# One 512-column matmul in place of two 256-column ones in 18 of the 32 groups of the experts' first product

## The chip, the cores and the metric

The kernel runs on one core of one Trainium2 chip. The metric is the device time of one execution in microseconds (us), given as the median of several runs. Five engines work side by side and meet at semaphores: TensorE (PE in the profile, its weight loads PEld), VectorE (DVE), ScalarE (ACT), GpSimd (POOL) and SyncE (SP, which here only issues DMAs).

## What is computed

The program is two transformer blocks on a sequence of 256 tokens of width 1024. The change touches one product of the first block's expert layer (PEER): each token picks 16 of 16384 one-neuron experts in each of 8 heads. The reference:

```python
u = expert_down[experts]
vv = expert_up[experts]
act = jax.nn.gelu(jnp.einsum("thkd,td->thk", u, hb, preferred_element_type=jnp.float32),
                  approximate=False)
return jnp.einsum("thk,thkd->td", (gates * act).astype(vv.dtype), vv)
```

`experts` and `gates` come from two rounds of top-16 per head over 128-wide score rows and their sums (the routing), and a softmax. The kernel does not gather expert rows: it multiplies all 16384 rows of `expert_down` with all 256 tokens, takes the GELU, and multiplies with a matrix that holds the gates at the picked places and zero elsewhere.

## The kernel before

**Precision.** Every large product is made of three matmuls in the type fp32r: a float32 operand is written as a high part, rounded to fp32r, and the rest as a low part. high x high, high x low and low x high are added up in PSUM. The activations' parts are `x_hi` and `x_lo` (each 8 tiles of 128 x 256, one behind the other in SBUF), the weights' parts are made on the fly.

**Units.** The weights come in chunks of 1 MB by SP's queue into a ring of four slots; a chunk is four units of 128 x 512. For each unit u ACT copies the high part into one of four buffers (`split_hi`, L287, which waits until PE is done with unit u - 4, semaphore `unit_used`), DVE subtracts it from the weights to get the low part (`split_lo`, L292, waits for the high part), and PE waits for the low part (`await_unit`). So DVE can be at most four units ahead of PE, and each unit passes ACT, DVE and PE in this order.

**The experts' first product** (L1874 to 1891 for PE) has 32 groups c of 8 units, 256 units in all. In a unit, PE makes 4 tiles m of 128 experts x 256 tokens, three matmuls of 256 columns each: 12 matmuls, each with its own weight load. The tiles of a group stand in two PSUM banks, and groups alternate between banks 0-1 and 2-3. One group later ACT applies the GELU from PSUM in two halves (`gelu`, after unit 3 of the next group): tokens 0 to 127 to the array `G` in SBUF, tokens 128 to 255 to a small buffer that is stored to DRAM after unit 4 (`store`, semaphore `s_st`). PE may use a group's banks again after the GELU (`s_G`).

**What else DVE does there.** The routing is written as a generator; after each `split_lo` a few of its instructions are issued. It has four rounds for the first 128 tokens, 19 units each (`pair_routing`, units 0 to 75), after each of which ACT makes one exponential (it loads another function table for that, and loads the GELU's table again at its next use), and then one long part for the other 128 tokens (`routing`, units 76 to 154). From unit 160 on (group 20, `GATE0`), one-hot rows made by DVE are multiplied by PE into banks 4 to 7 to build the gates. GpSimd scatters the gates of the first 128 tokens by indirect DMAs, beside all this.

Of the kernel before, what the change touches and what calls it, by code (L numbers as in the profile page):

```python
# [144 lines left out]
def build(nc, A, out):  # L145
    with ExitStack() as ctx:
# [17 lines left out]
        def sem(name):  # L164

            stage_sems.append(nc.alloc_semaphore(name))
            return stage_sems[-1]
# [51 lines left out]
            return v.rearrange("p (a b) -> p a b", b=shape[1]) if len(shape) == 2 else v  # L219


        x_hi, x_lo = atr(O_X_HI, KT, S), atr(O_X_LO, KT, S)
        w_hi, w_lo = ([atr(o, BUFFERS, UNIT)[:, i, :] for i in range(BUFFERS)] for o in (O_W_HI, O_W_LO))

# [74 lines left out]
        def three(pe, o, lhs, rhs, start, stop, **kw):  # L299

            for i, (a, b) in enumerate(((0, 0), (0, 1), (1, 0))):
                mm = pe.matmul(o, lhs[a], rhs[b], start=start and i == 0, stop=stop and i == 2,  # L302
                               skip_group_check=True, **kw)
            return mm

        def product_group(pe, c, g, rounds, kind, left, norm=None):

# [63 lines left out]
        def used_value(g):  # L371

            return g + 1 + BUFFERS
# [1411 lines left out]
        GATE0 = 20  # L1785
        PAIRS = NH // 2
        GU = 19
        slots = [8 * c + u for c in range(GATE0, 31) for u in (1, 4, 6)][:NB4]
        slot_of = {u: b for b, u in enumerate(slots)}
        one1 = [at(O_ONE + i * GT * P, GT, P) for i in range(2)]  # L1790
# [15 lines left out]
        def pair_cols(r):  # L1806
# [11 lines left out]
            "x_rows", "x_squares", "x_loaded", "acts_loaded0", "acts_loaded1", "weights", "weights_hi", "weights_lo",  # L1818
            "rows_done", "steps"))
        s_rd = (s_rd0, s_rd1)  # L1820
        s_late, s_gate, s_gt, s_gtc, s_grow = (sem(n) for n in (
            "late_tiles_loaded", "gate_column", "gate_turned", "gate_turned_out", "gate2_row"))
        x_back = at(O_R + TT * D, TT, D)
# [5 lines left out]
        with nc.Block() as block:  # L1829
# [31 lines left out]
            @block.tensor  # L1861
            def _(pe):
                def gates(b):

                    pe.wait_ge(s_o1, b + 1)
                    pe.wait_ge(s_o2, b + 1)
                    if b >= 4:
                        pe.wait_ge(s_ge, b - 3)
                    for j in range(GT):
                        mm = pe.matmul(ps[:, 4 + b % 4, j * P:(j + 1) * P], one1[b % 2][:, j, :], one2[b % 2][:, j, :],  # L1870
                                       start=True, stop=True)
                    mm.then_inc(s_gm, 1)

                for c in range(DG):  # L1874
                    if c >= 2:
                        pe.wait_ge(s_G, c - 1)
                    for k in range(KT):
                        u = KT * c + k
                        await_unit(pe, g0 + u, 0)
                        parts = [w[(g0 + u) % BUFFERS] for w in (w_hi, w_lo)]  # L1880
                        for m in range(4):
                            ms = slice(m * P, (m + 1) * P)
                            for i, (a, b) in enumerate(((0, 0), (0, 1), (1, 0))):
                                mm = pe.matmul(ps[:, c % 2 * 2 + m // 2, m % 2 * S:(m % 2 + 1) * S], parts[a][:, ms],  # L1884
                                               (x_hi, x_lo)[b][:, k, :], start=k == 0 and i == 0 and m % 2 == 0,
                                               stop=k == KT - 1 and i == 2, skip_group_check=True)
                        mm.then_inc(unit_used, 1)
                        if u == KT * GATE0 - 2:
                            pe.wait_ge(s_gn, 1)
                            transposes(pe, [(psf[:, 2048 + i * P:2048 + (i + 1) * P], pickT[:, i, :])  # L1890
                                            for i in range(3)]).then_inc(s_t, 1)
                        if u in slot_of:
                            gates(slot_of[u])

                def half(i, tt):

                    tile, c = divmod(i, 2)
                    q = tile // 4
                    ts = slice(tt * 512 + tile % 4 * P, tt * 512 + (tile % 4 + 1) * P)
                    return three(pe, ps[:, 4 + 2 * tt + c, :], [v[q][:, ts] for v in (a_hi, a_lo)],  # L1900
                                 [w[(g1 + i) % BUFFERS] for w in (w_hi, w_lo)], tile == 0, tile == P - 1)

                pe.wait_ge(s_ge, NB4)
                for i in range(2 * P - 4):
                    if i == 8:
                        keep_busy(pe, 1, 8)
                    if i % 8 == 0:
                        pe.wait_ge(s_al, i // 8 + 1)
                    await_unit(pe, g1 + i, 0)
                    half(i, 0)  # L1910
                    half(i, 1).then_inc(unit_used, 1)
                    if i == 8 * 29:
                        pe.wait_ge(s_gate, 1)
                        transposes(pe, [(ps[0:KT, 0, 0:P], mod_cols[:, 5 * KT:6 * KT])]).then_inc(s_gt, 1)
                for i in range(2 * P - 4, 2 * P):
                    await_unit(pe, g1 + i, 0)
                    mm = half(i, 0)
                mm.then_inc(s_rows, 1)
                for i in range(2 * P - 4, 2 * P):
                    half(i, 1).then_inc(unit_used, 1)  # L1920
                keep_busy(pe, 1, 18)

            @block.scalar
            def _(act):
                def gelu(c):
                    act.wait_ge(unit_used, used_value(g0 + KT * c + 7))
                    if c:
                        act.wait_ge(s_st, 16 * c)
                    tiles = psf[:, c % 2 * 1024:(c % 2 + 1) * 1024].rearrange("p (m t) -> p m t", t=S)
                    first = act.activation(G[:, 4 * c:4 * c + 4, 0:P], tiles[:, :, 0:P], ACT.Gelu)  # L1930
                    if c == DG - 1:
                        first.then_inc(s_G, 1)
                    else:
                        gelu_second(c, staged[c % 2])

                def gelu_second(c, row):

                    tiles = psf[:, c % 2 * 1024:(c % 2 + 1) * 1024].rearrange("p (m t) -> p m t", t=S)
                    act.activation(row.rearrange("p (m t) -> p m t", t=P), tiles[:, :, P:S], ACT.Gelu).then_inc(s_G, 1)

                def store(c):
# [22 lines left out]

                for u in range(KT * DG):
                    split_hi(act, n0 + u // UPC, g0 + u, u % UPC, 0)
                    if u % 8 == 3 and u > 8:
                        gelu(u // 8 - 1)
                    if u % 8 == 4 and u > 8:
                        store(u // 8 - 1)  # L1970
                    if u % GU == GU - 1 and u // GU < PAIRS:
                        act.wait_ge(s_route, u // GU + 1)
                        v = picks[1][:, pair_cols(u // GU)]
# [32 lines left out]
            def _(dve):  # L2006
# [155 lines left out]
                for u in range(KT * DG):  # L2162
                    if u == KT * DG - 1:
                        dve.wait_ge(s_ge, NB4)
                        weights(0)
                    split_lo(dve, n0 + u // UPC, g0 + u, u % UPC, 0)
                    r, v = divmod(u, GU)
                    if r < PAIRS:
                        if v == 0:
# [932 lines left out]
```

## Time and profile before

| | us |
|---|---|
| median of 3 runs | 1625.27 (1623.80 to 1626.78) |
| the profiled execution, its own time | 1623.15 |
| its span, first to last instruction | 1621.3 |
| experts' first product, unit 0 to the last | 285 to 686 |
| of it the 18 groups that the change touches | 285 to 495 |
| PE busy | 1568.1 (97%) |
| DVE busy | 1170.3 (72%) |
| ACT busy | 883.7 (55%) |

The profile is of one execution. Busy time is the time in which at least one record of an engine runs. The profiled execution's own time is 1.85 us more than its span, and 2.12 us under the median of the runs; a change in the span is carried over to the median as it is. Times of places in the program are counted from the start of the span. A unit is 1.44 us of PE, so a group is 11.5 us.

### The profile page before, as it was taken

How to read it: one execution, taken by the hardware profiler on the slowest of the kernel's cores; microseconds unless marked ns; L12 is line 12 of the kernel's file. 1: busy time of each engine (PE TensorE's matmuls, PEld its weight loads, DVE VectorE, ACT ScalarE, POOL GpSimd, SP SyncE). 2: the span in 40 equal slices, each digit the busy share in tenths (PEclk: the TensorE clock that was granted, in tenths of full speed). 3: DMA queues.
4: the chain of work that ended last, by engine and by line, in shares of the span. 5: the costliest groups of instructions: out<-in, count | busy, mean ns of one | idle time of the engine just before them, and what ended most of it. 6: DMA issues, size and time to landing. Idle time of an engine off the chain costs nothing. (4 is left out here: it accounts for less than half of the span.)

```text
span 1621.3 us, 26395 instructions
## 1 busy us (share of the span) xinstructions
PE 1568.1 (97%) x10328; PEld 1409.4 (87%) x10328; DVE 1170.3 (72%) x2251; ACT 883.7 (55%) x1518; POOL 264.0 (16%) x212
## 2 busy tenths in 40 slices
PE   7999899999999999999999999999999899999998
PEld 7977778999999999978888888897888787899987
DVE  6877765999897777666767787657886756654664
ACT  6775454656555554545555555546556645464553
POOL 1023000166667775000000000200000000000000
PEclk9999999999999999999999999999999999999999
DMA  9944843577777666566777666554443223545552
GB/s 350 372 157 132 314 164 127 171 206 203 209 200 198 171 161 175 196 240 242 258 282 294 235 243 230 187 190 155 132 155 130 78 79 105 181 154 184 183 182 104
DMA packets 136529, 313.41 MB, mean 193 GB/s; under 512 B 28416, under 2 KB 29016, under 8 KB 126936
## 3 DMA queue, kind: packets, MB, share of 16 engines
q1 hardware_dynamic: 102120, 285.34, 52.0%
q10 hardware_dynamic: 15360, 24.75, 4.3%
q0 software_dynamic: 18928, 1.66, 2.6%
q8 instruction: 82, 1.34, 0.3%
q14 instruction: 39, 0.32, 0.1%
HBM read 293.02 MB, written 18.69 MB: 192 GB/s over the span
## 5 line engine op out<-in xcount | busy, mean ns | idle before, releaser
L302 PE MATMUL ps<-parts,parts 128*128 128x512 f32 (+1 forms) x4992 | 964.1, 354 | 12.9 <-DVE parts L292 9.3
L302 PEld LDWEIGHTS ps<-parts,parts 128*128 128x128 f32 x4992 | 817.7, 190 | 147.0 <-DVE parts L292 11.3
L287 ACT CAST parts<-lead 128x512 fp32r<-128x512 f32 x940 | 578.6, 621 | 588.3 <-PE ps L302 392.5
L292 DVE TENSOR_TENSOR parts<-lead,parts 128x512 fp32r<-128x512 f32 x940 | 640.0, 688 | 341.2 <-ACT parts L287 336.9
L1884 PE MATMUL ps<-parts,parts 128*128 128x256 f32 x3072 | 378.2, 284 | 4.1 <-DVE parts L292 4.1
L1884 PEld LDWEIGHTS ps<-parts,parts 128*128 128x128 f32 x3072 | 370.9, 192 | 5.4 <-DVE parts L292 5.2
L1843 POOL DMA_INDIRECT gate_table<-mem x128 | 219.9, 1718 | 132.0 <-issue 76.4
L486 POOL DMA_DIRECT2D gate_rows<-mem x1 | 0.6, 594 | 372.3 <-DVE mem L2220 372.3
L378 PE MATMUL ps<-lead,mem 128*128 128x128 f32 (+3 forms) x289 | 38.1, 285 | 13.2 <-POOL lead L705 5.8
L378 PEld LDWEIGHTS ps<-lead,mem 128*128 128x128 f32 (+3 forms) x289 | 33.8, 141 | 18.3 <-issue 6.8
L2154 DVE TENSOR_TENSOR mem<-mem 128x1024 f32<-128x1024 f32 x32 | 39.0, 1218 | 3.3 <-DMA mem<-act_spill 3.3
L2160 DVE TENSOR_TENSOR parts<-mem,parts 128x1024 fp32r<-128x1024 f32 x32 | 39.0, 1218 | 0.5 <-ACT parts L1958 0.5
L2145 DVE TENSOR_SCALAR mem<-lead,mem 128x128 f32<-128x128 f32 x128 | 37.1, 358 | 0.0
L1958 ACT CAST parts<-mem 128x1024 fp32r<-128x1024 f32 x32 | 33.4, 1045 | 4.7 <-DVE mem L2154 4.7
L384 PE MATMUL ps<-lead 128*128 128x128 f32 x236 | 31.3, 293 | 3.0 <-DVE mem L1728 2.0
L384 PEld LDWEIGHTS ps<-lead 128*128 128x128 f32 x236 | 30.2, 207 | 4.2 <-DVE mem L1728 2.2
L1870 PE MATMUL ps<-mem 128*128 128x128 f32 x256 | 33.8, 275 | 0.0
L1870 PEld LDWEIGHTS ps<-mem 128*128 128x128 f32 x256 | 31.4, 192 | 0.0
L2352 PEld LDWEIGHTS ps<-mem 128*128 128x128 f32 x256 | 29.8, 192 | 0.6
L2352 PE MATMUL ps<-mem 128*128 128x128 f32 x256 | 29.9, 275 | 0.0
L2142 DVE TENSOR_SCALAR mem<-lead,mem 128x128 f32<-128x128 f32 x128 | 29.6, 296 | 0.0
L1366 PEld LDWEIGHTS ps<-mem 64*64 64x64 f32 x512 | 17.0, 144 | 5.4 <-POOL mem L1351 4.0
(364 smaller groups left out, 1066.5 us busy)
## 6 DMA issues: line engine op xcount, KB each, us to landing
lead<-in_peer_expert_down SPq DMA_DIRECT2D x64, 1024.0 KB, 5.6
lead<-in_peer_expert_up SPq DMA_DIRECT2D x64, 1024.0 KB, 4.7
lead<-in_w_in SPq DMA_DIRECT2D x50, 1024.0 KB, 5.1
lead<-in_w_ffn_in SPq DMA_DIRECT2D x22, 1024.0 KB, 5.2
mem<-in_w_ada SPq DMA_DIRECT2D x29, 512.0 KB, 5.9
lead<-in_w_ffn_out SPq DMA_DIRECT2D x11, 1024.0 KB, 5.0
lead<-in_w_ada SPq DMA_DIRECT2D x8, 1024.0 KB, 7.8
gate_table<-mem SPq DMA_DIRECT2D x4, 2048.0 KB, 17.5
```

Of the source, the lines that this page charges most:

```text
L287: act.copy(w_hi[g % BUFFERS], st.words(n, u * UNIT, UNIT)).then_inc(hi_ready, 1)
L292: dve.tensor_tensor(w_lo[g % BUFFERS], st.words(n, u * UNIT, UNIT), w_hi[g % BUFFERS].bitcast(F32), ALU.subtract).then_inc(lo_ready, 1)
L302: mm = pe.matmul(o, lhs[a], rhs[b], start=start and i == 0, stop=stop and i == 2, skip_group_check=True, **kw)
L378: last = pe.transpose(o, i, ident[0:i.shape[0], 0:i.shape[0]])
L384: pe.matmul(ps[:, bank, 0:P], ident, ident, start=True, stop=True)
L1843: pool.indirect_dma_start(out=cells, out_offset=bass.IndirectOffsetOnAxis(ap=picks[0][:, c:c + 1].bitcast(U32), axis=0), in_=picks[1][:, c ...
L1870: mm = pe.matmul(ps[:, 4 + b % 4, j * P:(j + 1) * P], one1[b % 2][:, j, :], one2[b % 2][:, j, :], start=True, stop=True)
L1884: mm = pe.matmul(ps[:, c % 2 * 2 + m // 2, m % 2 * S:(m % 2 + 1) * S], parts[a][:, ms], (x_hi, x_lo)[b][:, k, :], start=k == 0 and i == 0 ...
L2145: one = dve.tensor_scalar(one2[b % 2][:, j, :], iota, pick(1, b * GT + j), pick(2, b * GT + j), ALU.is_equal, ALU.mult)
L2154: dve.tensor_tensor(v, v, G[:, 4 * q:4 * q + 4, :].rearrange("p i (h t) -> p h i t", t=P), ALU.mult)\
L2160: dve.tensor_tensor(a_lo[q], got[q % 2], a_hi[q].bitcast(F32), ALU.subtract).then_inc(s_al, 1)
L2352: mm = pe.matmul(psf[:, 2048 + u * P:2048 + (u + 1) * P], k, q, start=True, stop=True)
```

## The change

For groups 0 to 17 (`SPLIT` = 18) the products high x high and high x low, which have the same stationary operand, become one matmul of 512 columns whose moving operand is both parts of the activations (`x_both`, two pieces of 256 columns). Their results stand side by side in a full PSUM bank: the left half gathers low x high and high x high, the right half high x low. So a group now takes four banks, and two groups take all eight. What was added up inside PSUM is added afterwards: ACT copies the right halves to SBUF (`cross`, after unit 3 of the next group), DVE adds the left halves to the copy (after `split_lo` of unit 5), and the GELU reads the sum from SBUF (after unit 7), with the store moved to unit 0 of the group after. The sums lie in rows of `G` that later groups fill. PE waits for the sum in place of the GELU before it uses the banks again, and for the last sum before the transposes at unit 158. Groups 18 to 31 are as before.

```diff
+        def sum_and_cross(pe, bank, w, k, start, stop):
+            pe.matmul(bank[:, 0:S], w[1], x_hi[:, k, :], start=start, stop=False, skip_group_check=True)
+            return pe.matmul(bank.rearrange("p (a t) -> p a t", a=2), w[0], x_both[:, :, k, :], start=False, stop=stop,
+                             skip_group_check=True)
...
+        SPLIT = 18
+        act_sum = [at(O_R + (72 + 4 * i) * S, 4, S) for i in range(2)]
...
-                        pe.wait_ge(s_G, c - 1)
+                        if c - 2 < SPLIT:
+                            pe.wait_ge(s_sum, c - 1)
+                        else:
+                            pe.wait_ge(s_G, c - 1)
...
+                            if c < SPLIT:
+                                mm = sum_and_cross(pe, ps[:, c % 2 * 4 + m, :], [w[:, ms] for w in parts], k,
+                                                   k == 0, k == KT - 1)
+                                continue
...
+                            pe.wait_ge(s_sum, SPLIT)
...
+                def cross(c):
+                    act.wait_ge(unit_used, used_value(g0 + KT * c + 7))
+                    act.copy(act_sum[c % 2], ps[:, c % 2 * 4:c % 2 * 4 + 4, S:2 * S]).then_inc(s_cross, 1)
...
                 def gelu(c):
-                    act.wait_ge(unit_used, used_value(g0 + KT * c + 7))
+                    if c < SPLIT:
+                        act.wait_ge(s_sum, c + 1)
+                    else:
+                        act.wait_ge(unit_used, used_value(g0 + KT * c + 7))
...
-                    if u % 8 == 3 and u > 8:
-                        gelu(u // 8 - 1)
-                    if u % 8 == 4 and u > 8:
-                        store(u // 8 - 1)
+                    c, v = u // 8 - 1, u % 8
+                    if v == 0 and 1 <= c <= SPLIT:
+                        store(c - 1)
+                    if v == 3 and 0 <= c < SPLIT:
+                        cross(c)
+                    if v == (7 if c < SPLIT else 3) and c >= 0:
+                        gelu(c)
+                    if v == 4 and c >= SPLIT:
+                        store(c)
...
+                    if u % 8 == 5 and 8 < u < 8 * (SPLIT + 1):
+                        c = u // 8 - 1
+                        dve.wait_ge(s_cross, c + 1)
+                        dve.tensor_tensor(act_sum[c % 2], ps[:, c % 2 * 4:c % 2 * 4 + 4, 0:S], act_sum[c % 2], ALU.add)\
+                            .then_inc(s_sum, 1)
```

How the instructions stand on the engines, with the names of the tiles: `parts0_49` and `parts1_50` are the activations' parts before (in the changed program `parts0_49` holds both), and the next two are the weights' high and low parts. Names of semaphores in brackets are those of the first use of a recycled semaphore, so `taps_loaded` stands for the copy of the right halves, `taps_transposed` for the sum. PE at unit 0, before:

```order
L1884 MATMUL ps<-parts0_49,parts2_51 128x256 [waits lo_ready]
L1884 MATMUL ps<-parts1_50,parts2_51 128x256
L1884 MATMUL ps<-parts0_49,parts3_52 128x256
L1884 MATMUL ps<-parts0_49,parts2_51 128x256
L1884 MATMUL ps<-parts1_50,parts2_51 128x256
L1884 MATMUL ps<-parts0_49,parts3_52 128x256
```

and in the changed program:

```order
L311 MATMUL ps<-parts0_49,parts2_51 128x256 [waits lo_ready]
L312 MATMUL ps<-parts0_49,parts1_50 128x512
L311 MATMUL ps<-parts0_49,parts2_51 128x256
L312 MATMUL ps<-parts0_49,parts1_50 128x512
L311 MATMUL ps<-parts0_49,parts2_51 128x256
L312 MATMUL ps<-parts0_49,parts1_50 128x512
```

A tile's three instructions are two now, with 768 columns as before. DVE around unit 13 (the third row from the end of the first list is its `split_lo`), before:

```order
L292 TENSOR_TENSOR parts_52<-lead,parts_51 128x512 [waits hi_ready]
L2029 MAX_INDEX mem<-mem 128x8 [waits cols_loaded]
L2029 MAX_INDEX mem<-mem 128x8
L292 TENSOR_TENSOR parts_52<-lead,parts_51 128x512 [waits hi_ready]
L2054 TENSOR_SCALAR mem<-mem 128x2x16 [waits cols_loaded]
L2055 TENSOR_SCALAR mem<-mem 128x2x16
```

and in the changed program:

```order
L293 TENSOR_TENSOR parts_51<-lead,parts_50 128x512 [waits hi_ready]
L2068 MAX_INDEX mem<-mem 128x8 [waits cols_loaded]
L2068 MAX_INDEX mem<-mem 128x8
L293 TENSOR_TENSOR parts_51<-lead,parts_50 128x512 [waits hi_ready]
L2209 TENSOR_TENSOR mem<-ps,mem 128x1024 [waits taps_loaded]
L2093 TENSOR_SCALAR mem<-mem 128x2x16 [waits cols_loaded]
L2094 TENSOR_SCALAR mem<-mem 128x2x16
```

One instruction of 128 x 1024 elements is put between a `split_lo` and the routing; nothing else of DVE's moves. ACT after unit 11, before:

```order
L1930 ACT_TABLE_LOAD
L1930 ACTIVATE mem<-ps 128x4x128 [waits unit_used]
L1939 ACTIVATE mem<-ps 128x512
L287 CAST parts_51<-lead 128x512 [waits unit_used,landed1]
L1943 DMA act_spill<-mem 128x512 [waits c_loaded]
```

and in the changed program:

```order
L1948 COPY mem<-ps 128x1024 [waits unit_used]
L288 CAST parts_50<-lead 128x512 [waits unit_used,landed1]
L288 CAST parts_50<-lead 128x512 [waits unit_used] x3
L1964 ACT_TABLE_LOAD
L1964 ACTIVATE mem<-mem 128x4x128 [waits taps_transposed]
L1973 ACTIVATE mem<-mem 128x512
L288 CAST parts_50<-lead 128x512 [waits unit_used,landed2]
L1977 DMA act_spill<-mem 128x512 [waits c_loaded]
```

The copy stands where the GELU stood; the GELU and its table load stand four units later and wait for DVE.

## Rows read from the trace of the kernel before

**Rows 1.** The page, parts 1 and 2: busy time by engine; DVE in 40 slices.

```profile
PE 1568.1 (97%) x10328; PEld 1409.4 (87%) x10328; DVE 1170.3 (72%) x2251; ACT 883.7 (55%) x1518; POOL 264.0 (16%) x212
...
DVE  6877765999897777666767787657886756654664
```

**Rows 2.** Busy time by stretch; the first is units 0 to 147, others single groups.

```profile
core 0: us, PE busy (x) PEld busy (x) DVE busy (x) ACT busy (x) POOL busy (x), PEclk, DMA share, GB/s
284.95:501.25 216.30, 214.32 (x1776) 213.43 (x1776) 203.94 (x629) 120.18 (x199) 120.91 (x71) 1.00 0.73 199
...
376.52:388.84 12.32, 12.32 (x105) 12.32 (x104) 12.11 (x38) 6.46 (x11) 6.01 (x4) 1.00 0.77 195
...
399.09:410.85 11.76, 11.76 (x101) 11.76 (x100) 9.56 (x38) 7.12 (x11) 6.93 (x5) 1.00 0.82 212
410.85:421.95 11.10, 11.10 (x95) 11.10 (x94) 10.28 (x46) 5.84 (x10) 9.58 (x6) 1.00 0.84 214
421.95:433.47 11.52, 11.52 (x98) 11.52 (x98) 9.43 (x31) 5.84 (x10) 4.90 (x4) 1.00 0.75 206
433.47:445.08 11.61, 11.61 (x99) 11.61 (x99) 10.40 (x43) 5.84 (x10) 5.09 (x3) 1.00 0.70 205
...
468.65:481.45 12.80, 12.80 (x109) 12.80 (x107) 12.63 (x33) 6.46 (x11) 8.27 (x5) 1.00 0.66 186
481.45:493.72 12.27, 11.60 (x95) 11.28 (x95) 12.17 (x20) 5.84 (x10) 7.49 (x5) 1.00 0.72 194
```

**Rows 3.** Who waited for whom, 284.95 to 501.25: us, times, longest.

```profile
ACT parts L287 <- PE ps L1884: 91.9, 113, 1.8
...
DVE parts L292 <- ACT parts L287: 11.4, 27, 1.8
PEld ps L1884 <- DVE parts L292: 4.6, 5, 2.5
```

**Rows 4.** DVE's waits alone, 284.95 to 399.1, then 399.1 to 460.

```profile
DVE parts L292 <- ACT parts L287: 5.7, 8, 1.8
DVE parts L292 <- ACT parts L287: 5.7, 19, 1.3
```

**Rows 5.** Weight loads: by line, 399 to 460; then by stretch, experts' second product.

```profile
L1884 PEld LDWEIGHTS ps<-parts,parts 128*128 128x128 f32 x510 | 61.3, 192 | 0.0
760.00:782.70 22.70, 18.80 (x101) 1.00 0.69 247
```

**Rows 6.** Groups by line and form, whole program: busy, mean ns, idle before.

```profile
L2767 ACT COPY mem<-ps 128x1024 f32<-128x1024 f32 x14 | 14.1, 1006 | 5.3 <-PE ps L302 5.3
L3032 DVE TENSOR_TENSOR mem<-mem,ps 128x1024 f32<-128x1024 f32 x5 | 6.1, 1212 | 0.0
```

**Rows 7.** Instructions in order of time: start, length, engine, line; around units 81 to 84.

```profile
400.29 0.69 DVE L292 TENSOR_TENSOR parts<-lead,parts 128x512 fp32r<-128x512 f32 x1
400.90 0.48 DVE L2013 MAX8 mem<-mem 128x8 f32<-128x128 f32 x2
401.73 0.69 DVE L292 TENSOR_TENSOR parts<-lead,parts 128x512 fp32r<-128x512 f32 x1 [0.35 <-ACT parts L287]
...
403.15 1.28 ACT L1930 ACT_TABLE_LOAD   x1
...
404.45 0.60 ACT L1930 ACTIVATE mem<-ps 128x512 f32<-128x512 f32 x1
404.94 0.59 ACT L1939 ACTIVATE mem<-ps 128x512 f32<-128x512 f32 x1
405.42 0.62 ACT L287 CAST parts<-lead 128x512 fp32r<-128x512 f32 x1
...
406.07 0.69 DVE L292 TENSOR_TENSOR parts<-lead,parts 128x512 fp32r<-128x512 f32 x1 [1.35 <-ACT parts L287]
```

**Rows 8.** PE in order of time, 476 to 492.

```profile
475.76 13.29 PE L1884 MATMUL ps<-parts,parts 128*128 128x256 f32 x108
489.72 2.54 PE L1884 MATMUL ps<-parts,parts 128*128 128x256 f32 x19 [0.68 <-DVE parts L292]
```

**Rows 9.** Stores of the GELU, 285 to 686: time from issue to landing.

```profile
DMA to landing us min/median/max: 2.0/4.2/7.7
```

**Rows 10.** Busy time by stretch, after unit 149, same columns as in rows 2.

```profile
502.80:514.90 12.10, 12.10 (x103) 12.10 (x102) 7.07 (x14) 7.33 (x12) 8.48 (x6) 1.00 0.82 213
```

More of the change, by code:

```diff
@@ L219, in atr @@
             return v.rearrange("p (a b) -> p a b", b=shape[1]) if len(shape) == 2 else v
+        x_both = atr(O_X_HI, 2 * KT * S).rearrange("p (a k t) -> p a k t", a=2, k=KT)
         x_hi, x_lo = atr(O_X_HI, KT, S), atr(O_X_LO, KT, S)
@@ L1820, in build @@
         s_rd = (s_rd0, s_rd1)
+        s_cross, s_sum = sem("experts_cross_copied"), sem("experts_summed")
         s_late, s_gate, s_gt, s_gtc, s_grow = (sem(n) for n in (
@@ L1924, in _, with products @@
             def _(act):
+                def cross(c):
+                    act.wait_ge(unit_used, used_value(g0 + KT * c + 7))
+                    act.copy(act_sum[c % 2], ps[:, c % 2 * 4:c % 2 * 4 + 4, S:2 * S]).then_inc(s_cross, 1)
+                def products(c):
+                    if c < SPLIT:
+                        return act_sum[c % 2]
+                    return psf[:, c % 2 * 1024:(c % 2 + 1) * 1024].rearrange("p (m t) -> p m t", t=S)
                 def gelu(c):
-                    act.wait_ge(unit_used, used_value(g0 + KT * c + 7))
+                    if c < SPLIT:
+                        act.wait_ge(s_sum, c + 1)
+                    else:
+                        act.wait_ge(unit_used, used_value(g0 + KT * c + 7))
                     if c:
                         act.wait_ge(s_st, 16 * c)
-                    tiles = psf[:, c % 2 * 1024:(c % 2 + 1) * 1024].rearrange("p (m t) -> p m t", t=S)
+                    tiles = products(c)
                     first = act.activation(G[:, 4 * c:4 * c + 4, 0:P], tiles[:, :, 0:P], ACT.Gelu)
@@ L1936, in gelu_second @@
                 def gelu_second(c, row):
-                    tiles = psf[:, c % 2 * 1024:(c % 2 + 1) * 1024].rearrange("p (m t) -> p m t", t=S)
+                    tiles = products(c)
                     act.activation(row.rearrange("p (m t) -> p m t", t=P), tiles[:, :, P:S], ACT.Gelu).then_inc(s_G, 1)
```

## Prediction

> **What bounds the kernel now.** Read the page first: PE is busy for 97% of the span, DVE for 72%, ACT for 55% [rows 1]. By that alone any time saved on PE is time saved. The second row of the page says otherwise for this place: between 285 and 500 us, which are slices 8 to 12 of 40, DVE stands at 9, 9, 9, 8, 9 tenths, the fullest it is anywhere. So next comes the table by stretch [rows 2]. From the low part of unit 0 to that of unit 148 are 216.3 us; PE is busy for 214.3 of them, DVE for 203.9, ACT for 120.2. Two engines are nearly full at once, and the change takes from the one and gives to the other. Single groups differ: 376 to 389 us has 12.11 busy of 12.32 for DVE, 469 to 481 has 12.63 of 12.80, but 422 to 433 only 9.43 of 11.52.
>
> The waits tell who leads [rows 3]. ACT waits 91.9 us for PE, so it has room. DVE waits 11.4 us in 27 pieces for ACT, which itself waits for PE: this is DVE being four units ahead, or held by a GELU with its table load. PE waits only 4.6 us for DVE, in 5 pieces. One of these is at 489.7 us, where PE stops for 0.68 us in a part of heavy routing [rows 8]: DVE is at PE's pace there and has no lead left. The 11.4 us fall into two halves: 8 waits of 5.7 us in all before 399 us, 19 waits of 5.7 us between 399 and 460, and none in the last 41 us [rows 4].
>
> **PE's side of the change.** A weight load begins every 0.120 us while 256 columns are streamed: the stretch of 61.0 us, to which the load that sticks out at its edge adds 0.19, holds 510 loads. Where all matmuls have 512 columns it is (22.70 + 0.19) / 101 = 0.227 us [rows 5]. A unit is 12 x 0.120 = 1.440 us now. It becomes 4 x (0.120 + 0.227) = 1.387 us, 0.053 less. Over 144 units that is 7.7 us, the most that the change can bring if nothing else moves, less what PE would wait for DVE anyway. No row shows 512 columns in two pieces of 256; from below the 0.227 holds, from above two spacings of 0.120, which gives no gain and no loss. I take 0.227, since the columns are the same in number.
>
> The Trainium skill, page "TensorE: Matmul & The Clock Gate", section "Back-to-back issue gap", has N / 2.4 + 2.5 ns for a matmul of N columns at the full clock: 109 ns and 216 ns, so by its figures a unit would lose only 10 ns, and the whole change 1.5 us of PE, an estimate. This case's trace has 120 and 227 in its place [rows 5], so the sum goes by the row; by the page it would be the rival of the unchanged pace, below.
>
> **DVE's side.** Each of the 18 groups adds one instruction of 128 x 1024 with one operand in PSUM. The same form is in the FFN, with 1.212 us a record [rows 6]. A record's last 0.08 us lie under the next one: a `split_lo` of 0.69 us at 400.29 is followed at 400.90 [rows 7]. So the add holds DVE for 1.13 us. The nearest other price is the record's full 1.21. Of the adds 17 come before unit 148: 19.2 us. The last one, after unit 149, is covered: DVE is busy for 7.07 of 12.10 us there [rows 10].
>
> Now the budget of DVE for units 0 to 147. 216.3 us less waits. A wait costs 11.4 us in the rows and the lost overlap besides, 27 x 0.08 = 2.2; so DVE's work is 216.3 - 13.6 = 202.7. With the adds it is 221.9, against 144 x 1.387 + 4 x 1.440 = 205.5 for PE. DVE is the bound by 16 us, and the stretch takes 221.9 us plus what DVE still waits.
>
> What it still waits, in three parts. First, the handoffs around the exponentials: ACT may only make one when a round of routing is done, and the next high part comes after it. That does not go with the change. What goes is the long part: the table load and the GELU, which hold the next high part for 405.42 - 403.15 = 2.27 us [rows 7], now stand where DVE is still at work, and the copy in their old place costs 0.9 to 1.0 [rows 6]. So of the longest wait, 1.8 us [rows 3], some 0.45 stay, and of three more short ones 0.3 each: 1.4 us. Second, groups 10 to 13, with little routing. DVE is busy for 9.56 + 10.28 + 9.43 + 10.40 = 39.7 us there [rows 2], about 1.5 less without the overlap, and 4.5 more with four adds: 42.7, against 44.4 for PE at its new pace. Of the 1.7 us part goes into a lead that DVE has to win back first, part is waited: between 0 and 1.7, I take 0.9. Third, ACT's new wait. The GELU waits for DVE's sum; behind it in ACT's queue stands the high part of the next group's first unit. From the sum on, ACT needs GELU and high part, about 1.0 + 0.6 us; DVE needs the rest of three units of routing and two `split_lo`, mostly 3 us. Only where the routing has a gap does DVE wait: I take 0.4 in all. The copy itself delays nobody: it is ready with PE's last unit of the group, and DVE asks for its result two units later.
>
> Sum: 221.9 + 1.4 + 0.9 + 0.4 = 224.6, less 216.3: 8.3 us. Then one thing behind the 18 groups. The last store is now issued after the high part of unit 152 and the next GELU, after unit 155, waits for it: three units, 4.3 us, where it was seven. A store takes 4.2 us at the middle and 7.7 at most to land [rows 9]; behind this GELU stand an exponential and the high part of unit 156. DVE has a lead by then that hides about 1 us. 0 to 3 us, I take 0.2. At unit 148 neither kernel has a lead [rows 8], so what DVE has lost there is lost for PE too, and from group 18 on PE runs at 1.440 as before and nothing gives it back: PE is full until the end of the stage. **+8.5 us.** On the profiled execution's 1623.15 that is 1631.7, on the median of 1625.27 it is 1633.8.
>
> Bounds of the sum: if all of DVE's waits are filled, +5.6; if none is, +19.2. The case's own range is +5.6 to +12: 1631 to 1637.
>
> **Rivals.**
> 1. PE's pace gains nothing (two pieces cost two spacings, or the page's rule). DVE stays the bound, but the middle groups give it 46.1 us in place of 44.4, so up to 1.7 us more are waited, and the same on a smaller scale elsewhere: +10.3, 1635.6. For it: the 0.013 us over the pure streaming time may belong to each piece. Against it: nothing but the row with 512 columns.
> 2. ACT becomes a link in a ring. The GELU waits for the sum, the next high part for the GELU, DVE for the high part. It decides from the point where DVE's work between sum and next group is under 1.6 us; if that were so in each group, with 0.6 us a group, it is 18 x 0.6 = 10.8 us more: +19, 1644. For it: DVE is behind everywhere now, so ACT will meet the sum late each time. Against it: the routing between them.
> 3. The adds are hidden, and the change does what it is made for: -7.7 us, 1617.6. Place: the waits of DVE [rows 4]. It decides when the adds need less than the waits, 13.6 / 17 = 0.8 us each, and fall where the waits are. Against it: no DVE instruction of 1024 elements is that short, and a third of the stretch has no wait at all.
> 4. In between: the adds cost about what the waits and PE's gain give, within 3.2 us of no change, at 1625. It needs adds of some 0.7 us, or routing that is less dense than the records say.
> That the change does not do what it says is not open: PE's list has two matmuls per tile.
>
> **How the numbers follow.** A difference within 0.2%, 3.2 us, is what a measurement of this kernel can't tell from no change. Forecast 0.60, rival 1 0.11, rival 2 0.14, rival 4 0.08, rival 3 0.07. Slower by over 0.2%: 0.60 + 0.11 + 0.14 = 0.85; same 0.08; faster 0.07. The range leaves out rivals 3 and 4 and the upper end of rival 2: 1629.5 to 1642.
>
> **What would show it.** In the changed profile: the 12 matmuls of a unit become 8, half of them 128 x 512, and where nothing waits a weight-load pair takes 0.347 us. DVE over 95% busy from 285 to about 510 us, its waits for ACT down from 11.4 to 2 or 3 us. PE's waits for DVE up from 4.6 to about 19 us, in many short pieces in groups 1 to 9 and 14 to 18. The stage's unit 148 at 510 in place of 502 us, and the last unit later by the same amount. An add of 1.21 us. Wrong would make it: adds much shorter than that; waits of ACT for the sum followed by waits of DVE for ACT (rival 2); a granted clock under 1.00 in this stage, which is 1.00 now in every stretch shown although PE stops [rows 2], and which I price at nothing.

## The result: 10 us slower, and DVE took the time

| | before | changed |
|---|---|---|
| median, 8 runs each, us | 1623.9 | 1633.9 |
| ratio of the runs | | 1.0067 (95% interval 1.0055 to 1.0079) |
| span of the profiled execution, us | 1621.3 | 1634.6 |
| low part of unit 0 to that of unit 148, us | 216.3 | 225.4 |
| low part of unit 0 to that of unit 255, us | 396.8 | 405.8 |

The ratio is 8.9 to 12.8 us. The stage accounts for 9.1 of it. The two profiled spans differ by 13.3 us; of the 4.3 us that the stage does not hold, 2.6 lie ahead of it and 1.7 behind it, in code that the change does not touch. The other runs of the changed kernel are between 1628.7 and 1635.1 us, so the profiled one, with 1636.34, is the longest; what is read from it below is the stage.

Parts 1 and 2 of the page of the changed kernel, the same rows as in [rows 1]:

```profile
PE 1573.3 (96%) x9752; PEld 1383.3 (85%) x9752; DVE 1188.8 (73%) x2269; ACT 900.7 (55%) x1536; POOL 268.6 (16%) x212
...
DVE  6877765999998777667676777657886756554664
```

DVE has 18.5 us more, ACT 17.0. The nines in DVE's row, broken by an 8 before, are five in a row now with an 8 behind them. The table by stretch, same columns as [rows 2]: units 0 to 147, then groups 10, 11 and 12, and two groups of heavy routing, 16 and 17:

```profile
287.55:512.92 225.37, 214.05 (x1200) 181.94 (x1200) 220.60 (x646) 135.69 (x215) 131.33 (x75) 1.00 0.72 190
...
408.78:419.10 10.32, 10.32 (x61) 8.97 (x60) 10.29 (x40) 6.52 (x11) 8.73 (x6) 1.00 0.96 237
419.10:430.26 11.16, 11.16 (x65) 9.69 (x64) 10.98 (x47) 6.75 (x11) 9.64 (x6) 1.00 0.86 208
430.26:441.18 10.92, 10.92 (x63) 9.49 (x62) 10.12 (x31) 6.76 (x11) 4.26 (x4) 1.00 0.79 216
...
478.27:491.98 13.71, 11.14 (x61) 8.98 (x59) 13.54 (x35) 6.86 (x12) 7.72 (x5) 1.00 0.65 173
491.98:505.38 13.40, 11.83 (x64) 9.79 (x64) 13.30 (x20) 6.72 (x11) 11.57 (x7) 1.00 0.71 177
```

DVE is busy for 220.6 of 225.4 us. The two heavy groups took 12.80 and 12.27 us before and take 13.71 and 13.40 now, 0.91 and 1.13 more: about one add each, and PE stands still in them for 2.57 and 1.57 us. The waits in the same stretch, as [rows 3]:

```profile
PEld ps L311 <- DVE parts L293: 16.7, 18, 2.5
PE ps L311 <- DVE parts L293: 11.3, 12, 2.4
ACT mem L1964 <- DVE mem L2209: 10.2, 7, 2.1
DVE parts L293 <- ACT parts L288: 4.1, 10, 1.8
```

PE's wait for DVE (at its weight loads) went from 4.6 to 16.7 us, DVE's for ACT from 11.4 in 27 pieces to 4.1 in 10. The third row is new: ACT's GELU waits for the sum, once for 2.1 us. These rows, here and in [rows 3], hold one wait of each engine that belongs to the start of the product and is the same in both kernels: PE's 2.5 us ahead of its first matmul, and DVE's 1.77 us ahead of the low part of unit 0. The first line is from before, the second from the changed kernel:

```profile
284.95 0.69 DVE L292 TENSOR_TENSOR parts<-lead,parts 128x512 fp32r<-128x512 f32 x1 [1.77 <-ACT parts L287]
```
```profile
287.55 0.69 DVE L293 TENSOR_TENSOR parts<-lead,parts 128x512 fp32r<-128x512 f32 x1 [1.77 <-ACT parts L288]
```

Between unit 0 and unit 148 DVE's waits are therefore 9.6 us in 26 pieces before and 2.3 in 9 with the change.

The add itself, DVE in order of time at unit 13:

```profile
305.45 0.67 DVE L293 TENSOR_TENSOR parts<-lead,parts 128x512 fp32r<-128x512 f32 x1
306.04 1.22 DVE L2209 TENSOR_TENSOR mem<-ps,mem 128x1024 f32<-128x1024 f32 x1
307.18 0.17 DVE L2093 TENSOR_SCALAR mem<-mem 128x32 uint32<-128x32 uint32 x1
```

It begins 0.59 us after the low part, and the next instruction 1.14 us after it. It waits for nothing: ACT's copy is there. This is so 18 times, with 1.133 to 1.135 us from start to start each time.

### The profile page after: what moved, and what is told of

Its sections match the earlier page's. It is cut to its first block and busy times, and to the rows that moved or that the text cites. A ratio compares the mean times of both kernels' runs of the same rounds, so it can differ in the third digit from the quotient of the medians.

```text
span 1634.6 us, 25280 instructions
## 1 busy us (share of the span) xinstructions
PE 1573.3 (96%) x9752; PEld 1383.3 (85%) x9752; DVE 1188.8 (73%) x2269; ACT 900.7 (55%) x1536; POOL 268.6 (16%) x212
## 5 line engine op out<-in xcount | busy, mean ns | idle before, releaser
L1855 POOL DMA_INDIRECT gate_table<-mem x128 | 224.6, 1754 | 136.4 <-issue 78.9
L312 PE MATMUL ps<-parts,parts 128*128 128x512 f32 x576 | 203.8, 397 | 0.0
L311 PE MATMUL ps<-parts,parts 128*128 128x256 f32 x576 | 164.2, 285 | 12.9 <-DVE parts L293 11.3
L1903 PE MATMUL ps<-parts,parts 128*128 128x256 f32 x1344 | 169.5, 285 | 0.7 <-DVE parts L293 0.7
L311 PEld LDWEIGHTS ps<-parts,parts 128*128 128x128 f32 x576 | 108.7, 189 | 20.3 <-DVE parts L293 16.7
L387 PE MATMUL ps<-lead,mem 128*128 128x128 f32 (+3 forms) x289 | 37.6, 283 | 13.3 <-POOL lead L714 5.8
L2184 DVE TENSOR_SCALAR mem<-lead,mem 128x128 f32<-128x128 f32 x128 | 36.5, 354 | 0.0
L1882 PE MATMUL ps<-mem 128*128 128x128 f32 x256 | 33.8, 275 | 0.0
L1882 PEld LDWEIGHTS ps<-mem 128*128 128x128 f32 x256 | 31.4, 192 | 0.0
```

The costliest lines, as they stand in the source:

```text
L311: pe.matmul(bank[:, 0:S], w[1], x_hi[:, k, :], start=start, stop=False, skip_group_check=True)
L312: return pe.matmul(bank.rearrange("p (a t) -> p a t", a=2), w[0], x_both[:, :, k, :], start=False, stop=stop, skip_group_check=True)
L387: last = pe.transpose(o, i, ident[0:i.shape[0], 0:i.shape[0]])
L1855: pool.indirect_dma_start(out=cells, out_offset=bass.IndirectOffsetOnAxis(ap=picks[0][:, c:c + 1].bitcast(U32), axis=0), in_=picks[1][:, c ...
```

## Experiments

Each run names what it changes against the changed kernel or the one before. The figure for the stage is from the low part of unit 0 to that of unit 255 in its profile; it was 396.8 us before and 405.8 with the change. The texts of what was expected count one unit further, to the first low part of the next product, and so have 399.1 and 408.1 for the same stage; 2.3 less gives the figures used here. Ratios are against runs of the kernel before on the same chip.

### The add made tiny

```diff
-                        dve.tensor_tensor(act_sum[c % 2], ps[:, c % 2 * 4:c % 2 * 4 + 4, 0:S], act_sum[c % 2], ALU.add)\
-                            .then_inc(s_sum, 1)
+                        dve.tensor_tensor(act_sum[c % 2][:, :, 0:2], ps[:, c % 2 * 4:c % 2 * 4 + 4, 0:2],
+                                          act_sum[c % 2][:, :, 0:2], ALU.add).then_inc(s_sum, 1)
```

> The changed kernel, but DVE's add covers 2 of the 256 columns of each tile (8 elements a partition in place of 1024); matmuls, ACT's copy, the later GELU and all waits stay. The sum of the other columns is left out. My theory, DVE's time is what the change costs: 17 x 1.13 us leave the stretch up to unit 148, PE becomes the bound again at 1.41 us a unit, and the kernel is 2 us faster than before, about 1622 (stage from unit 0 to unit 255 about 397 us, where before it is 399.1 and with the change 408.1). Rival, ACT's ring (the GELU waits for the sum, the next high part for the GELU): the handshakes are all still there, so it stays within 2 us of the changed kernel, 1632 or more.

Measured: ratio 0.999 (0.998 to 0.9999), stage 395.3 us, 1.4 less than before and 10.5 less than with the change. Its waits from unit 0 to unit 148:

```profile
PEld ps L311 <- DVE parts L293: 8.0, 9, 2.5
DVE parts L293 <- ACT parts L288: 7.6, 18, 1.8
```

All handshakes are in place, and the loss is gone. So DVE's time makes it, not the waits that came with it. It also shows how little there was to win: with an add that costs nearly nothing the kernel is 1.4 us faster in the stage, at the edge of what the timing can tell. PE still waits 8.0 us for DVE, 3.4 more than before, since the routing alone fills DVE in many units.

### The 512-column matmul taken apart

```diff
-            return pe.matmul(bank.rearrange("p (a t) -> p a t", a=2), w[0], x_both[:, :, k, :], start=False, stop=stop,
-                             skip_group_check=True)
+            pe.matmul(bank[:, 0:S], w[0], x_hi[:, k, :], start=False, stop=False, skip_group_check=True)
+            return pe.matmul(bank[:, S:2 * S], w[0], x_lo[:, k, :], start=False, stop=stop, skip_group_check=True)
```

> The changed kernel with the 512-column matmul taken apart again: high x high into the left half and high x low into the right half, two matmuls of 256 columns; everything behind it (copy, add, GELU, waits) as in the changed kernel. PE is back at 1.44 us a unit where nothing waits. My theory: since DVE is the bound, PE's gain of 0.027 us a unit is nearly worthless, and this costs only 1 us more than the change: +10 to +11 us on before. If PE's pace decided, it would be 144 x 0.027 = 3.9 us slower than the change.

Measured: ratio 1.0063 (1.0044 to 1.0083), stage 406.8 us, 1.0 more than the change. This is the cost of the change without its gain: 10.0 us. The gain that PE's larger matmul brings is 1.0 us in this kernel, by the stages of one profile each; the ratios, 1.0063 and 1.0067, do not separate the two kernels.

### One piece in place of two, and the order of the matmuls

The next three ask only how long a unit takes PE. First the moving operand in one piece:

```diff
-            return pe.matmul(bank.rearrange("p (a t) -> p a t", a=2), w[0], x_both[:, :, k, :], start=False, stop=stop,
-                             skip_group_check=True)
+            return pe.matmul(bank, w[0], atr(O_X_HI, 2 * KT * S)[:, S * k:S * k + 2 * S], start=False, stop=stop,
+                             skip_group_check=True)
```

> The changed kernel, with the 512 columns of the moving operand in one piece (tiles k and k + 1 of the high part, which lie behind each other), so the products are not the right ones; times only. In the changed kernel a pair of 256 and 512 columns takes 0.353 us where the rows of before give 0.347. If the second piece costs the difference, the pair is 0.347 here and a unit without waits 1.387 us; if the mix of 256 and 512 does, it stays at 0.353. The kernel's time falls by 1 us at most against the change, as DVE is the bound.

Then four matmuls of 256 columns and after them four of 512, in place of taking turns:

```diff
-                            if c < SPLIT:
-                                mm = sum_and_cross(pe, ps[:, c % 2 * 4 + m, :], [w[:, ms] for w in parts], k,
-                                                   k == 0, k == KT - 1)
-                                continue
+                            if c < SPLIT:
+                                pe.matmul(ps[:, c % 2 * 4 + m, 0:S], parts[1][:, ms], x_hi[:, k, :], start=k == 0, stop=False,
+                                          skip_group_check=True)
+                                continue
...
+                        if c < SPLIT:
+                            for m in range(4):
+                                mm = pe.matmul(ps[:, c % 2 * 4 + m, :].rearrange("p (a t) -> p a t", a=2),
+                                               parts[0][:, m * P:(m + 1) * P], x_both[:, :, k, :], start=False,
+                                               stop=k == KT - 1, skip_group_check=True)
```

> The changed kernel with the eight matmuls of a unit in another order: the four of 256 columns (low x high) first, then the four of 512. In the changed kernel they alternate, and a pair takes 0.353 us; in one piece or two makes no difference there (run e3). If the alternation costs the 0.006 us, a unit without waits is 4 x 0.120 + 4 x 0.227 = 1.387 us here; if columns and pieces do, it stays at 1.413. As DVE is the bound, the kernel's time falls by 1 us at most against the change, to some +8.5 on before.

And both:

```diff
-                                mm = pe.matmul(ps[:, c % 2 * 4 + m, :].rearrange("p (a t) -> p a t", a=2),
-                                               parts[0][:, m * P:(m + 1) * P], x_both[:, :, k, :], start=False,
+                                mm = pe.matmul(ps[:, c % 2 * 4 + m, :], parts[0][:, m * P:(m + 1) * P],
+                                               atr(O_X_HI, 2 * KT * S)[:, S * k:S * k + 2 * S], start=False,
```

> The order of e5 (four matmuls of 256 columns, then four of 512) and the moving operand in one piece as in e3 (the wrong tile for the second half, so times only). Where nothing waits, e5 has 1.403 us a unit and the alternating order 1.413 with one piece or two. If the second piece costs the rest of e5, a unit is 1.387 us here; if the change between 256 and 512 columns does, it stays at 1.403.

Weight loads in the 48 us from 412 on, where PE never waits: the changed kernel, then one piece, then the other order, then both, then the matmul taken apart (length, busy us and count, granted clock, DMA share, GB/s):

```profile
412.00:460.00 48.00, 41.64 (x273) 1.00 0.83 215
```
```profile
412.00:460.00 48.00, 41.63 (x273) 1.00 0.82 213
```
```profile
412.00:460.00 48.00, 41.90 (x274) 1.00 0.83 214
```
```profile
412.00:460.00 48.00, 41.93 (x274) 1.00 0.82 217
```
```profile
412.00:460.00 48.00, 48.00 (x401) 1.00 0.81 212
```

With the 0.19 us of the load at the edge, a pair of loads takes 2 x 48.19 / 273 = 0.353 us in the changed kernel, where the sum of the two spacings in [rows 5] is 0.347. From the starts of 153 loads in a row, which are 19 units, it is 1.413 us a unit in the changed kernel, 1.413 with one piece, 1.403 in the other order and 1.403 in the other order with one piece. So the second piece of the moving operand costs nothing that shows.

But 0.353 us is not the price of the two sizes side by side. The same weight loads earlier in the changed kernel, units 1 to 13, and then with one piece:

```profile
290.10:307.40 17.30, 15.12 (x101) 1.00 0.57 175
```
```profile
290.10:307.10 17.00, 14.99 (x100) 1.00 0.59 177
```

From the first of these 101 starts to the last, a pair takes 0.347 us and a unit 1.387, the sum of the two spacings in [rows 5] and the forecast's figure. At 307.5 us PE stands still for DVE, and when it goes on at 309.6 a unit takes 1.413. At 401.7 us the same change of pace comes without a stop. The kernels in which the sizes take turns have both paces, at the same granted clock of 1.00; 1.413 is the one of the groups with light routing. In the other order a unit takes 1.403 in the early stretch too. So the order saves 0.010 us in the one place and costs 0.016 in the other. What sets the pace is open.

The stage: 406.1 us with one piece (ratio 1.0063, 1.0043 to 1.0083), 406.0 in the other order (ratio 1.0045, 1.0027 to 1.0063) and 406.0 with both, which was executed once; in the last two, 0.3 us of it was lost by unit 8, where PE's granted clock was at half for 3.4 us. PE's pace hardly matters to the stage.

### Two adds in place of one

```diff
+                        dve.tensor_tensor(G[:, 80:84, :], ps[:, c % 2 * 4:c % 2 * 4 + 4, 0:S], act_sum[c % 2], ALU.add)
                         dve.tensor_tensor(act_sum[c % 2], ps[:, c % 2 * 4:c % 2 * 4 + 4, 0:S], act_sum[c % 2], ALU.add)\
```

> The changed kernel with a second DVE instruction of the same form and size ahead of each add, which writes to a place that nobody reads; the result is unchanged. My theory: nothing hides it any more, 17 to 18 x 1.13 us = 19 to 20 us more than the change, stage 427 to 428 us, about 1653. If part of the adds still lies in waits of DVE, it is less, by the waits that are left (some 3 us in the changed kernel).

Measured: ratio 1.0193 (1.0176 to 1.0211), median 1652.7 us, stage 423.4 us, less than the 425 to 426 that was expected. Units 0 to 147 took 242.2 us, 16.8 more than with the change, for 17 x 1.13 = 19.2 us of DVE. Of the other 2.4 us, 1.5 went into waits of DVE that the change had left (3.0 us in 5 pieces here, 4.1 in 10 there, and the overlap); the rest no row shows. So the price of an add climbs with the fill of DVE: from none to one, 10.5 us of stage; from one to two, 17.6. The profiled execution is the fastest of four, 1648.0 us, so the second figure may be too low.

One thing here was not in the plan: PE stood still for up to 3.0 us at a time, and its granted clock fell to half twice. The whole stretch, then the second of the two places:

```profile
284.91:527.10 242.19, 219.38 (x1200) 185.34 (x1200) 238.94 (x662) 136.09 (x215) 144.87 (x84) 0.98 0.68 177
...
503.50:510.10 6.60, 5.66 (x19) 4.47 (x18) 6.57 (x14) 2.15 (x3) 5.69 (x4) 0.50 0.63 154
```

DVE did not stop for it: it was busy for 6.57 of 6.60 us there, and its two waits behind the first place, at 312 us, are 0.5 us together, as in the changed kernel with its clock at 1.00. So the slower clock does not carry the result.

### Six groups where DVE has room, six where it has not

Both kernels make only six groups the new way, in the order of the run above; they differ in one line. The other groups keep two banks, the first of them bank 0 or 4 up to group 17.

```diff
-        SPLIT = 18
+        SPLIT = range(8, 14)
+        bank0 = lambda c: c % 2 * (4 if c < 18 else 2)
...
-                            if c < SPLIT:
+                            if c in SPLIT:
...
-                    if v == (7 if c < SPLIT else 3) and c >= 0:
+                    if v == (7 if c in SPLIT else 3) and c >= 0:
```

> Only the six groups 8 to 13, where DVE has room beside the routing, get the 512-column matmul, the copy, the add and the later GELU, with the matmuls of a unit in the order of e5; the other 26 are as before (their bank is 0 or 4 in groups 0 to 17). My theory, the adds cost only where DVE has no room: PE gains 48 x 0.053 = 2.5 us (1.3 if a unit stays at 1.413), less about 1 us that the thinner lead costs behind group 13: 1 to 2 us faster than before. Rival, each add costs what it costs in the changed kernel (9.06 / 18 = 0.5 us): 3 us slower than before.

Measured: ratio 1.0001 (0.999 to 1.0012), stage 396.3 us, 0.45 less than before. Adds and gain together cost nothing, where the rival had 3 us; but the 1 to 2 us that were expected of it did not come either. PE's waits for DVE, first up to 445 us, then from there to unit 148 at 502:

```profile
PEld ps L1904 <- DVE parts L293: 3.5, 3, 2.5
...
PEld ps L1904 <- DVE parts L293: 2.3, 2, 1.4
```

Before, it was 3.7 and 0.9 us in the same two stretches. At unit 104 the stage was 1.4 us ahead of the kernel before, at unit 120 only 0.5. PE stands still for 1.4 us more in groups 14 to 18, where the routing is heavy: most of what PE gained, it waits. Whether its faster pace or the last of the adds took DVE's lead, this run does not separate.

```diff
-        SPLIT = range(8, 14)
+        SPLIT = range(2, 8)
```

> As e6, but with the six groups 2 to 7, in the rounds of the routing where DVE is nearly full. My theory: 6 x 1.13 = 6.8 us of DVE, of which 1 to 2 us go into the waits after the exponentials, so the stage is 4 to 6 us longer at unit 80, and groups 10 to 13 give back at most nothing, since PE is the bound there: +4 to +6 us. Rival: the same 3 us as in e6, wherever the groups are.

Measured: ratio 1.0027 (1.0015 to 1.0038), stage 401.8 us, 5.0 more than before. The same code on as many groups costs 5.0 us here and nothing there. The row of DVE's waits in units 0 to 147 has 9.6 us in 22 pieces, of 11.4 before: 1.8 of the 6.8 us of adds found a wait to go into, and 5.0 did not.

### GpSimd adds

```diff
+        DVE_ADDS = range(8, 14)
+        act_both = [at(O_R + 72 * S, 4, 2 * S) for i in range(2)]
+        act_sum = [b[:, :, S:2 * S] for b in act_both]
...
+                        pool.wait_ge(s_cross, c + 1)
+                        pool.tensor_tensor(act_sum[c % 2], act_both[c % 2][:, :, 0:S], act_sum[c % 2],
+                                           ALU.add).then_inc(s_sum, 1)
...
-                    if u % 8 == 5 and 8 < u < 8 * (SPLIT + 1):
+                    if u % 8 == 5 and u // 8 - 1 in DVE_ADDS:
...
+                    first = S if c in DVE_ADDS else 0
+                    act.copy(act_both[c % 2][:, :, first:2 * S], ps[:, c % 2 * 4:c % 2 * 4 + 4, first:2 * S])\
+                        .then_inc(s_cross, 1)
```

> All 18 groups as in e5, but only groups 8 to 13 are added by DVE. For the other twelve ACT copies both halves (128 x 2048) and GpSimd adds them in SBUF, between its scatters. My theory, only DVE's time is in the way: DVE does 11 adds fewer before unit 148, 12.5 us, and the stage is 2 to 4 us shorter than before, about 1621. What can spoil it: GpSimd takes 1.45 us for 128 x 512, so about 2.9 for an add, and twelve are 35 us in a queue that has 39 us of room before the gates are read; ACT waits for a late sum in the GELU with the next high part behind it. Then it is at before or a few us over.

Measured: ratio 1.0148 (1.0129 to 1.0167), stage 429.7 us, 32.9 more than before. GpSimd's add, and who waited for whom up to 530 us:

```profile
L1857 POOL TENSOR_TENSOR mem<-mem 128x1024 f32<-128x1024 f32 x12 | 34.8, 2901 | 27.9 <-ACT mem L1969 27.9
```
```profile
PEld ps L1914 <- DVE parts L293: 30.3, 25, 2.9
POOL mem L1857 <- ACT mem L1969: 27.9, 3, 15.1
...
ACT mem L1986 <- POOL mem L1857: 22.8, 5, 8.5
DVE parts L293 <- ACT parts L288: 12.2, 14, 4.8
```

The add takes 2.90 us, as estimated, and the twelve were 34.8 us. The rest was not. GpSimd reaches an add behind some scatters, the sum comes up to 8.5 us late, and ACT stands with the next high part behind its GELU. But that is not the main loss: DVE's waits for ACT are 12.2 us, where they were 11.4 before and 4.1 with the change. The stretch from unit 0 to unit 148, and the low parts in it:

```profile
285.30:529.94 244.64, 219.56 (x1200) 184.94 (x1200) 231.49 (x634) 145.69 (x216) 162.97 (x87) 0.97 0.65 175
```
```profile
L293 DVE TENSOR_TENSOR parts<-lead,parts 128x512 fp32r<-128x512 f32 x148 | 119.9, 813 | 13.0 <-ACT parts L288 12.2 <-issue 0.4
```

The stretch is 28.3 us longer than before, and DVE is busy for 27.6 us more (231.49 against 203.94 in [rows 2]), though it makes only six adds, 6.8 us. The mean low part takes 0.81 us in place of 0.68. (The other 4.6 us of the 32.9 come by unit 160, where the last add holds one more low part, for 3.2 us.) DVE and GpSimd in order of time show why:

```profile
384.39 4.08 DVE L293 TENSOR_TENSOR parts<-lead,parts 128x512 fp32r<-128x512 f32 x1 [0.40 <-issue]
```
```profile
384.92 3.00 POOL L1857 TENSOR_TENSOR mem<-mem 128x1024 f32<-128x1024 f32 x1
```

A low part of 0.68 us that meets GpSimd's add lasts until 0.55 us after the end of it. This is so ten times in the stretch, nine low parts and one other instruction of DVE with both operands in SBUF, which take 1.7 to 4.4 us, 22.7 us more in all than the same instructions alone. Instructions of DVE with one operand were not held: in the add at 300.12 us four of them run at their usual length before a low part stands still. Two with both operands in SBUF that had begun ahead of an add kept their length as well, two others that had begun ahead were held. So the work that was taken from DVE came back as time in which DVE was held, and it was more than twelve adds of 1.13 us would have cost. The granted clock was 0.97 in this stretch; what that cost is not separated, and the profiled execution is the slowest of five, 1657.8 us with a median of 1649.4. It is no version to keep, and a finer place for the adds in GpSimd's queue was not tried.

### The GELU one unit later

```diff
                     if v == 0 and 1 <= c <= SPLIT:
+                        gelu(c - 1)
+                    if v == 1 and 1 <= c <= SPLIT:
                         store(c - 1)
...
-                    if v == (7 if c < SPLIT else 3) and c >= 0:
+                    if v == 3 and c >= SPLIT:
                         gelu(c)
```

> The changed kernel, with the GELU of the 18 groups one unit later (after unit 0 of the group after, the store after unit 1), so that ACT doesn't wait for DVE's sum. In the changed kernel ACT waits 12.0 us for it, in 8 pieces. My theory, these waits cost nothing, as DVE has its own work meanwhile: the stage stays within 1 us of the change's 408.1 us. Rival, ACT as a link in a ring: the stage gets 3 us shorter or more.

Measured: ratio 1.0072 (1.0047 to 1.0096), stage 406.3 us. The waits up to unit 148:

```profile
PEld ps L311 <- DVE parts L293: 17.9, 20, 2.5
...
DVE parts L293 <- ACT parts L288: 4.0, 9, 1.8
ACT mem L1964 <- DVE mem L2211: 0.5, 1, 0.5
```

ACT's wait for the sum is 0.5 us here. Unit 148 comes 225.3 us after unit 0, where the change has 225.4. So in the changed kernel nobody paid for that wait.

## Why the prediction was right, and where its steps missed

**The direction and the size.** +8.5 us were forecast, 1633.8 as the median; the stage grew by 9.1 and the medians differ by 10.0. The reason given is the one that the runs show: DVE's time. The tiny add takes the loss away, the second add brings another 17.6 us, and going back to PE's old pace moves the stage by 1.0 us. Of the other signs, DVE is busy for 98% of the stretch, where over 95% was forecast, and PE's waits for DVE rose to 16.7 us, where it was about 19.

**PE's side.** Here a step missed in part. 1.387 us a unit was taken, from two spacings measured in places with one size of matmul only. It is what units 1 to 13 take, but in the groups with light routing, where the sum used it, a unit takes 1.413, so PE's gain there was half of what was put down, 0.027 us a unit in place of 0.053. The bound from above, no gain, was given, and the measured value lies in its middle; the reason written beside it, two pieces, is not the cause, since one piece takes as long. The Trainium skill's figures for a matmul by itself, page "TensorE: Matmul & The Clock Gate", section "Back-to-back issue gap", give 109 + 216 = 325 ns for a pair of 256 and 512 columns; the trace has 347 to 353 ns. Their gain of 10 ns a unit is also not what came, 27 to 53 ns. Since DVE was the bound, the miss cost the forecast little: taking the other half of the gain away as well, in the run without the large matmul, cost 1.0 us, and rival 1, with no gain at all, is 10.0 us there, where 10.3 was worked out.

**DVE's budget.** 224.6 us were forecast for units 0 to 147 and 225.4 measured. The add, 1.13 us, is what it is. That the rest came so near is in part luck. The forecast took all of the 11.4 us of waits out of the 216.3; but 1.77 of them, and one overlap, lie ahead of unit 0. Without them DVE's work before was 216.3 - 9.6 - 2.1 = 204.6 us in place of 202.7, and with the adds 223.8 in place of 221.9. Measured in the same way it is 225.4 less 2.3 of waits and 9 x 0.08 of overlap, 222.4. So the work was put 1.9 us too low by a misread row, and came out 1.4 below the corrected sum; the two misses nearly cancel. A wait for ACT that is shorter than the overlap shows in neither trace as a wait, so the line between work and waits is less firm than their sum.

What is left to wait was 2.7 us in the forecast and is 3.0 with the overlap. DVE's waits in the changed kernel, first up to 409 us, the one ahead of unit 0 included, then from there to 465:

```profile
DVE parts L293 <- ACT parts L288: 3.0, 5, 1.8
DVE parts L293 <- ACT parts L288: 1.1, 5, 0.3
```

The second row, with its overlap, is 1.5 where 0.9 was taken. The first, without the wait ahead of unit 0, is 1.2 in 4 pieces, 1.5 with overlap, where 1.8 was taken (1.4 for the exponentials, 0.4 for the ring). The long wait behind the first exponential went as forecast. Before, and then with the change:

```profile
314.26 0.69 DVE L292 TENSOR_TENSOR parts<-lead,parts 128x512 fp32r<-128x512 f32 x1 [1.81 <-ACT parts L287]
```
```profile
316.52 0.69 DVE L293 TENSOR_TENSOR parts<-lead,parts 128x512 fp32r<-128x512 f32 x1 [0.34 <-ACT parts L288]
```

**The last store.** 0.2 us was put down for the GELU of group 18 that waits for it, 0 to 3 as bounds. ACT in order of time around it:

```profile
516.56 0.33 ACTq L1977 DMA_DIRECT2D act_spill<-mem  x1
...
519.71 0.62 ACT L288 CAST parts<-lead 128x512 fp32r<-128x512 f32 x1 [0.82 <-PE ps L1903]
520.23 0.59 ACT L1964 ACTIVATE mem<-ps 128x512 f32<-128x512 f32 x1
```

The store was issued at 516.6 and the GELU went at 520.2 without a pause, so it cost nothing. The stage is longer by 9.07 us at unit 148 and by 9.06 at unit 255: nothing behind the 18 groups gave or took.

**Rival 2, the ring through ACT,** did not come. ACT met the sum late as was feared, 12.0 us in 8 pieces over all 18 groups, and the late GELU shows that it is free. With GpSimd in DVE's place the sum was late by up to 8.5 us, against 2.1, and DVE did wait for ACT behind it, for 4.8 us at the longest; but most of the loss there is another thing, DVE held by GpSimd's adds.

**Rival 3, the adds hidden:** it needed adds of 0.8 us that fall where the waits are. Run with six groups in the right place they cost nothing in sum, and still no time is won. The forecast had said that a gain of 7.7 us was the most; with the add all but gone it was 1.4, as PE's waits for DVE grew by 3.4 us: DVE sets the time of unit 148 in the kernel before as well.

## What to carry to other kernels

When work is moved from the engine with 97% to one with 72%, the share over the span says nothing; make the budget of the receiving engine for the stretch in question, its own waits as the only room, and see who sets the time at the end of that stretch before and after. Six equal groups cost nothing where the receiver waited and 5.0 us where it did not. A row of waits over a window can hold one that ends at its first instruction and is not of the window at all; here it was 1.8 of 11.4 us. Work that is moved to a third engine has to be watched on the receiver's neighbours too: twelve adds on GpSimd made DVE's own instructions 22.7 us longer. And a faster engine gains nothing in a stretch that ends at another one's heels: it only arrives earlier at the wait.

## What was new of the hardware

Matmuls of 256 and 512 columns that take turns, each with its own weight load, have two paces at the same granted clock of 1.00: 0.347 us a pair, the sum of the spacings of streams of either size, and 0.353. In the changed kernel the first gives way to the second at a stop of PE at 307.5 us, and at 401.7 us without one; what sets the pace is open. In blocks of four of each a unit of eight takes 1.403 us, between the two (1.387 and 1.413). Whether the 512 columns come in one piece or two, 8 KB apart, changes neither pace.

An fp32 add of 128 x 1024 takes GpSimd 2.90 us in SBUF, where DVE has 1.22 with one operand in PSUM. Twelve such adds held ten instructions of DVE with both operands in SBUF, nine of them 0.68 us long alone and one 1.22 us, until behind the end of the add: they took 1.7 to 4.4 us, while instructions with one operand kept their length. Two with both operands that had begun ahead of an add were not held.
